# Summing a 32-token piece in two column groups in turn, its sum begun with the x rows

## What was changed

A piece q now sums in two of the four column groups: group s = q % 4 for its even slots and group s + 2 (mod 4) for its odd ones. Its sum in group s begins with the x rows (`begin_parts`, ahead of the piece's first pair of slots), once the piece two before has been copied out. At its end ScalarE copies only the 32 rows of the other group to `part`, and TensorE adds them to group s. TensorE does this after the first pair of the next piece (k == 2 in place of k == 0); ScalarE's place in its own order stays at k == 0.

```diff
             def gather_parts(q):          # ScalarE
 
-                act.wait_ge(v_free, 2 * TOPK * (q + 1))
-                S.copy(part[:, :], acc[:, :])
-                act.drain().then_inc(part_ready, 1)
                 m, s = q // 4, q % 4
                 r = slice(s * SUB, (s + 1) * SUB)
+                other = slice((s + 2) % 4 * SUB, (s + 2) % 4 * SUB + SUB)
+                act.wait_ge(v_free, 2 * TOPK * (q + 1))
+                S.copy(part[other, :], acc[other, :])
+                act.drain().then_inc(part_ready, 1)
                 act.wait_ge(sub_ready, q + 1)
                 S.copy(xt[m % 2][r, :], acc[r, :])
...
             def gather_parts(q):          # TensorE
...
+                other = slice((s + 2) % 4 * SUB, (s + 2) % 4 * SUB + SUB)
                 pe.wait_ge(part_ready, q + 1)
                 for half in range(2):
                     cols = slice(half * 512, half * 512 + 512)
-                    T.matmul(acc[r, cols], rept[:, :], part[:, cols], start=True, stop=False)
-                    last = T.matmul(acc[r, cols], ident[r, r], xt[m % 2][r, cols], start=False, stop=True)
+                    last = T.matmul(acc[r, cols], ident[other, other], part[other, cols], start=False, stop=True)
                 last.then_inc(sub_ready, 1)
+
+            def begin_parts(q):
+
+                m, s = q // 4, q % 4
+                r = slice(s * SUB, (s + 1) * SUB)
+                if q >= 2:
+                    pe.wait_ge(sub_out, q - 1)
+                for half in range(2):
+                    cols = slice(half * 512, half * 512 + 512)
+                    T.matmul(acc[r, cols], ident[r, r], xt[m % 2][r, cols], start=True, stop=False)
...
-                    if k == 0 and g > 0 and g % 2 == 0:
+                    if k == 2 and g > 0 and g % 2 == 0:
                         gather_parts(g // 2 - 1)
...
                         if k == 1:
                             pe.wait_ge(wk_ready, g + 1)
-                            if g > 0 and g % 2 == 0:
-                                pe.wait_ge(sub_out, g // 2)
+                            if g % 2 == 0:
+                                begin_parts(g // 2)
...
                             for i in (k - 1, k):
-                                j = i % 4 * SUB
+                                own = i % 2 == 0
+                                j = (g // 2 + (0 if own else 2)) % 4 * SUB
                                 last = T.matmul(acc[j:j + SUB, cols], wk[:, g % 2, i, :], ring[:, NU + (TOPK * g + i) % NV, cols],
-                                                start=g % 2 == 0 and i < 4, stop=g % 2 == 1 and i >= TOPK - 4)
+                                                start=not own and g % 2 == 0 and i == 1, stop=not own and g % 2 == 1 and i == TOPK - 1)
```

## The program it belongs to

```python
def peer(xblocks, w_q, sub_keys_1, sub_keys_2, expert_u, expert_v):
    def block(xb):
        ...
        g = jax.nn.softmax(top.astype(jnp.float32), axis=-1).astype(xb.dtype)
        u = jnp.take(expert_u, idx, axis=0)
        a = jax.nn.gelu(jnp.einsum('thkd,td->thk', u, xb), approximate=False)
        ve = jnp.take(expert_v, idx, axis=0)
        return jnp.einsum('thk,thkd->td', g * a, ve)
    return lax.map(block, xblocks)
...
    x = x + peer(blocks, peer_w_q, peer_sub_keys_1, peer_sub_keys_2, peer_u, peer_v).reshape(B, T, D_MODEL)
...
    y_prompt = rmsnorm(xp, norm_final_w)
```

## Baseline

| | |
|---|---|
| median of 3 runs | 3407.85 us (3407.82 to 3428.5) |
| the profiled execution | time 3407.55 us, span 3405.4 us |
| granted TensorE clock, mean | 0.835 of full |
| PE busy (matmul) | 2532.7 us, 74% |
| VectorE busy | 2082.2 us, 61% |
| GpSimd busy | 1996.9 us, 59% |
| ScalarE busy | 579.0 us, 17% |
| HBM | 350 GB/s over the span |
| indirect gathers | 84.0% of 16 DMA engines' span |

### One profiled run, no edit

How to read it: one execution, slowest core, us unless ns; L and a number is a source line. 1 busy time by engine, 2 the same in 40 slices (tenths; PEclk the granted TensorE clock), 3 DMA queues, 4 the chain that set the end, 5 groups by cost and what they waited for, 6 DMA issues and landing times.

```text
span 3405.4 us, 34264 instructions
## 1 busy us (share of the span) xinstructions
PE 2532.7 (74%) x11223; PEld 1039.6 (31%) x11223; DVE 2082.2 (61%) x5202; ACT 579.0 (17%) x1055; POOL 1996.9 (59%) x2128
## 2 busy tenths in 40 slices
PE   8993687778676989966877687667766786779565
PEld 4562242224122533322432233223322341125111
DVE  1116766777675456546656766777677766765653
ACT  2201211211121111112111211121112111210101
POOL 0003666666765456545556766676776676665674
PEclk9996888798887899987876888789887997786778
DMA  5045999999999999999889999999999999998997
GB/s 192 28 162 197 378 358 387 373 393 386 408 376 357 351 352 398 339 375 385 317 331 360 396 370 401 370 404 395 407 392 379 395 405 389 380 355 300 380 406 303
DMA packets 341544, 1194.18 MB, mean 351 GB/s; under 512 B 37688, under 2 KB 46776, under 8 KB 339320
## 3 DMA queue, kind: packets, MB, share of 16 engines
q0 software_dynamic: 304128, 1107.43, 84.0%
q1 hardware_dynamic: 37240, 84.57, 6.6%
HBM read 1176.36 MB, written 15.60 MB: 350 GB/s over the span
## 4 chain that ended last, share of the span: by engine, by line
PE 41%; DMA 24%; POOL 16%; DVE 7%; issue 7%; DVEq 2%; SPq 1%; ACT 1%; ACTq 0%; POOLq 0%
PE acc L1373 13%; DMA ring<-in_peer_v_dram,idx 12%; DMA ring<-in_peer_u_dram,idx 10%; POOL ring L487 8%; POOL ring L479 8%; PE mx L1306 6%; PE acc L1135 5%; PE mx L1296 4%; DVE ring L1068 4%; PE mx L1150 4%; PE h2p L1329 2%; PE acc L1339 1%; PE acc L1340 1%; DMA proj_scratch<-weights 1%; DVEq L977 1%
## 5 line engine op out<-in xcount | busy, mean ns | idle before, releaser
L1373 PE MATMUL acc<-ring,wk 128*32 128x512 f32 x4224 | 1225.6, 744 | 672.0 <-DMA ring<-in_peer_v_dram,idx 599.5
L1068 DVE SCALAR_TENSOR_TENSOR ring<-ring,h2p 128x1024 f32<-128x1024 f32 x1056 | 1282.7, 1216 | 682.9 <-DMA ring<-in_peer_u_dram,idx 585.6
L487 POOL DMA_INDIRECT ring<-in_peer_v_dram,idx x1056 | 997.0, 944 | 712.2 <-PE acc L1373 442.7
L479 POOL DMA_INDIRECT ring<-in_peer_u_dram,idx x1056 | 997.8, 945 | 675.0 <-issue 281.6
L1373 PEld LDWEIGHTS acc<-ring,wk 128*32 128x32 f32 x4224 | 252.3, 124 | 1455.4 <-issue 1365.8
L1306 PEld LDWEIGHTS mx<-reg,weights 128*128 128x128 f32 x2304 | 283.1, 204 | 74.1 <-issue 72.9
L1306 PE MATMUL mx<-reg,weights 128*128 128x128 f32 (+1 forms) x2304 | 297.3, 289 | 0.9 <-ACTq L626 0.9
L1135 PE MATMUL acc<-weights,ring 128*128 128x512 f32 (+1 forms) x384 | 159.4, 574 | 0.0
L668 ACT ACTIVATE gl<-dots 128x16 f32<-128x16 f32 x66 | 14.2, 216 | 768.5 <-DVEq L1071 768.4
L1296 PE MATMUL mx<-weights,reg 128*128 128x512 f32 (+1 forms) x288 | 139.9, 639 | 0.0
L1329 PE MATMUL h2p<-ch,ident 32*32 32x512 f32 x528 | 86.8, 784 | 61.4 <-DVEq L1071 61.3
(11 more groups left out here) (261 smaller groups left out, 2093.0 us busy)
## 6 DMA issues: line engine op xcount, KB each, us to landing
weights<-in_w_in_dram SPq DMA_DIRECT2D x10, 2048.0 KB, 19.2
ring<-in_peer_u_dram,idx POOLq DMA_INDIRECT x1056, 7.5
ring<-in_peer_v_dram,idx POOLq DMA_INDIRECT x1056, 7.3
weights<-in_peer_w_q_dram SPq DMA_DIRECT2D x8, 2048.0 KB, 11.5
weights<-in_w_out_dram SPq DMA_DIRECT2D x2, 4096.0 KB, 18.0
proj_scratch<-weights SPq DMA_DIRECT2D x20, 256.0 KB, 5.9
pj<-proj_scratch SPq DMA_DIRECT2D x7, 644.0 KB, 14.4
xt<-in_x_prompt_dram SPq DMA_DIRECT2D x8, 512.0 KB, 7.0
```

The source lines that it names most:

```text
L479: pool.indirect_dma_start(ring[:, n % NU, :], None, u_d, bass.IndirectOffsetOnAxis(ap=idx[:, g % 4, k:k + 1], axis=0)).then_inc(u_in[n % N ...
L487: pool.indirect_dma_start(ring[:, NU + n % NV, :], None, v_d, bass.IndirectOffsetOnAxis(ap=idx[:, g % 4, k:k + 1], axis=0)).then_inc(v_in[ ...
L1068: V.scalar_tensor_tensor(ring[:, n % NU, :], ring[:, n % NU, :], 1.0, h2p[:, :], ALU.mult, ALU.mult, accum_out=dots[:, (g + 1) % 2, k:k + ...
L1373: last = T.matmul(acc[j:j + SUB, cols], wk[:, g % 2, i, :], ring[:, NU + (TOPK * g + i) % NV, cols], start=g % 2 == 0 and i < 4, stop=g % ...
```

## On the chip

Run time went up by 0.51%.

| | before | after |
|---|---|---|
| median | 3410.92 us (42 runs) | 3421.48 us (42 runs) |
| ratio, 95% interval | 1 | 1.0051 [1.0036, 1.0067] |
| the profiled execution: time, span | 3407.55, 3405.4 us | 3439.1, 3437.0 us |
| PE busy | 2532.7 us | 2614.4 us |
| granted TensorE clock, mean | 0.835 | 0.829 |

The kernel got slower by 0.3 to 0.5%, 11 to 17 us. The ratio leaves out eight of the 42 runs of before, which lie over 1.5% above its fastest and count as slow; the medians of all runs differ by 10.6 us.

A forecast was written before the change was run, and what follows sets the result against it. The prediction took GpSimd's gather queue as pacing the kernel, at least 2.6 ms for 1056 slots, delayed by late v slots. Half of 32 piece ends at 4 us, 64 us, came off, giving 3343 us, range 3275 to 3405.

The forecast's parts named there:

- The first pair thus starts some 4 us earlier: At piece ends: copies off TensorE's path, x rows before and closing matmuls behind the first pair (about 2 us each).
- the 6.2 us: Piece end from 1994.19 to 2000.40 at full clock: last sum, 1.01 us copy, four matmuls, 1.00 us copy, next sum.
- The second piece end: Another piece end: ScalarE's copy ends at 1722.92, followed by a GpSimd wait of 8.61 us that TensorE ends.
- Half of 32 ends at 4 us is 64 us: Gain forecast: half the piece ends taken as exposed, each saving 4 us, 64 us in all.
- the chain's shares: Two boundary matmul lines at 1% each of the chain, against about 4% if all 33 ends were on it.
- TensorE as a whole loses 3.5 to 4 us less per piece: At piece ends: with both copies off its path, TensorE loses about 3.5 to 4 us less per piece.
- GpSimd can use only one free v slot per 2.49 us, so the lost overlap mostly costs TensorE's other work: Backlog of four slots: 1.94 us with four column groups, two turns with two; said to cost mostly TensorE's other work.
- the warning: Way to slower: TensorE, with a mix step behind every backlog, loses 1.9 us of overlap in 70 to 100 places.
- ScalarE is held longer too: At piece ends: ScalarE is held until TensorE is past the first pair; no size given.
- The other side: Lost overlap plus ScalarE's later steps held further, about 3450 us; slower by over 1% had chance 0.12.

## Review

### Why the prediction was wrong

**The main cause.** The gain did not come because the x rows were put behind TensorE's wait for the next group's weights. In the changed kernel, at ten of the 13 piece ends with no mixing step in between, VectorE delivers these weights 4.2 to 5.7 us after the last sum. Nothing that is merely moved out of that time makes the next sum start earlier, and the x rows came on top: the median of these ends grew from 6.3 to 8.2 us. Moving that one call ahead of the wait took the kernel from 3421 to 3366 us (ratio to before 1.0051 and 0.9893, some 54 us less by these), and adding the x rows just before a piece's last pair gave 3368 us. The second cause is of like size and explains why the result lies above the kernel before: the sum goes into two column groups instead of four, and four slots waiting together then take 3.63 us of TensorE at the full clock, where they could take 1.94. Two groups alone, put into the kernel before, cost 1.2% [0.45%, 2.0%], about 42 us. The change's other parts gave back only some 25 us of that, 1.0123 against 1.0051. With the x rows out of the way they give back about 78 us, 1.0123 against 0.9893. Each ratio is good to some 0.7%, so the 25 us are not clear of nothing, and the 78 us need not be more than the 59 us that leaving the piece ends out gave. Which of the two causes is the larger, 54 us or 42 us, is not shown. A change with four groups kept and the ends reordered was not run.

**"The first pair thus starts some 4 us earlier": wrong.** This is the step that failed. The prediction priced the piece end by what stood in it, two copies and four matmuls, and took 4 of the 6.2 us off. It did not ask what else the next sum waits for. At the end that it quoted, VectorE had the weights written 5.1 us after the last sum, so that at most 1.1 of the 6.2 us could be won there. The x rows were placed behind that event, and the first pair came 8.5 us after the last sum. Over all 32 inner ends it started 1.2 us earlier on the mean and not 4; with the x rows ahead of the wait, 3.4 us earlier.

**The second piece end, read wrongly.** The prediction took a wait of GpSimd of 8.61 us as following ScalarE's copy that ended at 1722.92. The wait had begun at 1719.15, and TensorE was on a mixing step when the copy ended:

```profile
1721.82 3.84 PE L1306 MATMUL mx<-reg,weights 128*128 128x128 f32 x32
1725.59 1.91 PE L1373 MATMUL acc<-ring,wk 128*32 128x512 f32 x8
```

So the copy held nothing there. What could be won at such an end was the closing matmuls' time.

**"Half of 32 ends at 4 us is 64 us": the right size for another change.** With all piece ends left out the kernel took 3341 us, 1.7% less than before, or 59 us. The time between sums fell by 4.1 us an end there, and a little under half of it reached the kernel's time. So both factors fit the ends left out, the half in part by luck, since it was a guess from the chain's shares. But this is nearly the whole price of the ends, and the prediction took it as the likely gain of a change that removes no work.

**"TensorE as a whole loses 3.5 to 4 us less per piece": right in part.** At the 19 ends with mixing steps the time between sums fell by 2.9 us on the mean; at the 13 others it grew by 1.1 us. At ends with mixing steps TensorE is the last to be ready. There, closing the sum behind the first pair is worth much: with the x rows ahead of the wait, closing behind the first pair instead of ahead of it made 36 us of difference (3366 and 3402 us), of which a part may be the clock.

**"GpSimd can use only one free v slot per 2.49 us, so the lost overlap mostly costs TensorE's other work": mis-sized.** The sum of the prediction has nothing for it, and it measured 42 us. The places were fewer than the 70 to 100 of the warning, 51 in the trace, and the loss was smaller than its 1.9 us: a run of four slots took 3.10 us on the mean before and 4.09 us after. But the cost showed in the time: the sum's matmuls got 56 us busier with two groups alone, and the kernel 42 us slower. GpSimd's idle time before v gathers grew by 32 us. How each late run of four slots reaches GpSimd was not followed one by one.

**"ScalarE is held longer too": true, its price open.** It idled 386.0 us before the copy of the sum, against 171.3 us, and VectorE's last scaling of a tile waited for it, 5.01 us at one tile. Letting ScalarE take the sum three slots later left the time as it was, ratio 1.0053, but also nearly all of the hold, 356.9 us. With the closing ahead of the first pair the hold fell to 92.2 us and the kernel was 36 us slower, so the hold costs less than what that order gives.

**The other side.** The stated way to slower, about 3450 us, named the lost overlap, which is one of the two causes, and ScalarE's hold, whose part is not shown. The wait for the weights was in neither.

### What to carry to other kernels

Before pricing a gap by the work in it, list every wait of the instruction that ends it, and when each is met without that work: the gain is only what lies beyond the next-latest one. When work is moved to the head of a stage, put whatever does not need that stage's late input ahead of its wait, in an in-order queue above all. And a shape that looks idle on average, such as four column groups for two slots at a time, can be what lets a late engine catch up: price it in the stretches of backlog.

### What was unexpected of the hardware

An idle stretch of 5.10 us on TensorE was followed by a stretch at granted clock 0.52, after 1.00 ahead of it and in it. The x rows and the first pair behind it took 3.43 and 3.63 us instead of 1.90 and 1.91. With the x rows run inside that stretch they took 1.90 us, but the stretch behind it, from 1976.8 to 1982.0, had 0.68, and the first pair still took 3.51 us. A shorter idle stretch did the same in the kernel before: 2.62 us of it ahead of a piece's last pair, which then took 3.21 us at a granted clock of 0.58. The rows, of the stretch with 0.68 first, then of before:

```profile
1976.80:1982.00 5.20, 5.17 (x12) 0.90 (x12) 4.64 (x16) 0.00 (x0) 3.81 (x5) 0.68 1.03 413
...
1988.00:1990.90 2.90, 0.32 (x4) 0.00 (x0) 2.90 (x5) 2.75 (x5) 1.87 (x2) 1.00 0.93 343
1990.90:1994.20 3.30, 3.21 (x8) 0.60 (x8) 1.97 (x5) 1.27 (x3) 2.54 (x3) 0.58 1.00 318
```

Over the 32 inner ends the first pair ran at under 0.8 of the full clock at 10 in the kernel before, 24 in the changed one, 18 with the x rows ahead of the wait, and 26 with two column groups alone. So the misplaced wait cost the x rows their clock, 878 ns against 678 ns for one, but the slow first pair is not its doing alone. What makes the two-group kernels slower there was not tested.
